# A new order of four engines' instructions in the steps of a delta-rule phase

## The edit

The loop over steps is turned for each engine, so that its body begins at another place of the same repeating list: TensorE and ScalarE begin later in the list (w1, w2, w3 stand where w0, w1, w2 stood), VectorE and GpSimd run from s = -1 with a wn1 = s + 1. Beyond this turn, neighbours change places. No instruction is added or dropped. The banks that `take` gives follow the new order of TensorE's program.

Here m, x and q are `m_lv`, `x_lv`, `q_lv` with the level, a stroke marks the second pair of a w, and c(i,h) is `c_half(8w1+i, h)`. Parts of the diff:

```diff
@@ TensorE
+                if 1 <= w1 < NW:
+                    c_half(8 * w1 + 3, 0)
+                if 0 <= w2 < NW:
+                    m_lv(2 * w2, 4)
+                if 1 <= w1 < NW:
+                    c_half(8 * w1 + 3, 1)
+                if 0 <= w2 < NW:
+                    x_lv(2 * w2, 4)
+                    q_lv(2 * w2, 4)
+                    kk(2 * w2 + 1, 1)
...
-                if 1 <= w0 < NW:
-                    c_half(8 * w0 + 3, 0)
-                    c_half(8 * w0 + 3, 1)
-                if 0 <= w1 < NW:
-                    m_lv(2 * w1, 4)
-                if 0 <= w2 < NW:
-                    o_prod(2 * w2 + 1, 1)
-                if 0 <= w1 < NW:
-                    kk(2 * w1 + 1, 1)
-                    q_lv(2 * w1, 4)
-                    x_lv(2 * w1, 4)
@@ ScalarE
+                    x_up(2 * w1, 3)
                     ktv_copy(2 * w1, 0)
-                    x_up(2 * w1, 3)
                     vscale(2 * w1, 0)
...
                 if 1 <= w1 < NW:
+                    silu(8 * w1 + 6)
                     silu(8 * w1 + 7)
@@ VectorE
                 if 0 <= w1 < NW:
                     masked(2 * w1, 6)
+                    rhs_(2 * w1, 0)
                     u_up(2 * w1, 6)
-                    rhs_(2 * w1, 0)
                     masked(2 * w1 + 1, 1)
@@ GpSimd
                     xreset(2 * w1 + 1)
+                    decay(2 * w1, 0)
                 if 1 <= w0 < NW:
                     square(w0, 2)
-                if 0 <= w1 < NW:
-                    decay(2 * w1, 0)
-                if 1 <= w0 < NW:
                     square(w0, 3)
```

More of the change, by code:

```diff
@@ L433, in pe_program @@
                 if 1 <= w1 < NW:
+                    c_half(8 * w1 + 1, 0)
+                    c_half(8 * w1 + 1, 1)
+                if 0 <= w2 < NW:
+                    m_lv(2 * w2, 2)
+                if 0 <= w3 < NW:
+                    ks(2 * w3 + 1, 1)
+                if 0 <= w2 < NW:
+                    ee(2 * w2 + 1, 1, 1)
+                    x_lv(2 * w2, 2)
+                    q_lv(2 * w2, 2)
+                if 0 <= w3 < NW:
+                    z_half(2 * w3 + 1, 1, 0)
+                    z_half(2 * w3 + 1, 1, 1)
@@ new lines, in pe_program @@
+                if 0 <= w2 < NW:
+                    m_lv(2 * w2, 3)
+                if 0 <= w3 < NW:
+                    vv(2 * w3 + 1, 1)
+                    ytr(2 * w3, 1)
+                if 1 <= w1 < NW:
+                    c_half(8 * w1 + 2, 0)
+                    c_half(8 * w1 + 2, 1)
+                if 0 <= w2 < NW:
+                    q_lv(2 * w2, 3)
+                    x_lv(2 * w2, 3)
+                    ktr(2 * w2, 0)
+                    gg(2 * w2, 0)
+                if 1 <= w1 < NW:
+                    c_half(8 * w1 + 3, 0)
@@ new lines, in pe_program @@
+                if 0 <= w2 < NW:
+                    m_lv(2 * w2, 4)
+                if 1 <= w1 < NW:
+                    c_half(8 * w1 + 3, 1)
+                if 0 <= w2 < NW:
+                    x_lv(2 * w2, 4)
+                    q_lv(2 * w2, 4)
+                    kk(2 * w2 + 1, 1)
+                if 0 <= w3 < NW:
+                    o_prod(2 * w3 + 1, 1)
+                if 1 <= w1 < NW:
+                    c_half(8 * w1 + 4, 0)
+                if 0 <= w3 < NW:
+                    s_prod(2 * w3 + 1, 1)
@@ new lines, in pe_program @@
+                if 0 <= w2 < NW:
+                    m_lv(2 * w2, 5)
+                if 1 <= w1 < NW:
+                    c_half(8 * w1 + 4, 1)
+                if 0 <= w2 < NW:
+                    z_half(2 * w2, 0, 0)
+                    z_half(2 * w2, 0, 1)
+                    q_lv(2 * w2, 5)
+                    x_lv(2 * w2, 5)
+                    z_half(2 * w2, 1, 0)
+                    z_half(2 * w2, 1, 1)
+                    m_lv(2 * w2, 6)
+                    ks(2 * w2, 0)
+                    ktr(2 * w2, 1)
+                    x0(2 * w2 + 1)
+                    q_lv(2 * w2, 6)
@@ new lines, in pe_program @@
+                if 0 <= w3 < NW:
+                    ytr(2 * w3 + 1, 0)
+                if 1 <= w1 < NW:
+                    css_one(w1, 0)
+                    c_half(8 * w1 + 5, 0)
+                    css_one(w1, 1)
+                if 0 <= w2 < NW:
+                    m_lv(2 * w2 + 1, 1)
+                    vv(2 * w2, 0)
+                if 1 <= w1 < NW:
+                    c_half(8 * w1 + 5, 1)
+                if 0 <= w2 < NW:
+                    q_lv(2 * w2 + 1, 1)
+                    x_lv(2 * w2 + 1, 1)
+                    s_prod(2 * w2, 0)
+                    gg(2 * w2, 1)
+                    gg(2 * w2 + 1, 0)
+                    m_lv(2 * w2 + 1, 2)
+                    o_prod(2 * w2, 0)
@@ new lines, in pe_program @@
+                if 1 <= w1 < NW:
+                    css_one(w1, 2)
+                    css_one(w1, 3)
+                if 0 <= w2 < NW:
+                    q_lv(2 * w2 + 1, 2)
+                    x_lv(2 * w2 + 1, 2)
+                if 1 <= w1 < NW:
+                    c_half(8 * w1 + 6, 0)
+                    c_half(8 * w1 + 6, 1)
+                if 0 <= w2 < NW:
+                    m_lv(2 * w2 + 1, 3)
+                if 0 <= w3 < NW:
+                    ytr(2 * w3 + 1, 1)
+                if 0 <= w2 < NW:
+                    ks(2 * w2, 1)
@@ L434, in pe_program @@
+                if 1 <= w1 < NW:
                     c_half(8 * w1 + 7, 0)
+                if 0 <= w2 < NW:
+                    q_lv(2 * w2 + 1, 3)
+                if 1 <= w1 < NW:
                     c_half(8 * w1 + 7, 1)
                 if 0 <= w2 < NW:
-                    q_lv(2 * w2 + 1, 3)
                     x_lv(2 * w2 + 1, 3)
+                    ktr(2 * w2 + 1, 0)
                     vv(2 * w2, 1)
@@ L446, in pe_program @@
                     ee(2 * w1, 0, 0)
+                    ee(2 * w1, 0, 1)
                 if 0 <= w2 < NW:
[L448 to L449 removed]
+                    q_lv(2 * w2 + 1, 4)
+                    x_lv(2 * w2 + 1, 4)
                 if 0 <= w1 < NW:
[L451 removed]
                     kk(2 * w1, 0)
[L453 to L457 removed]
                 if 0 <= w2 < NW:
@@ L461, in pe_program @@
                     m_lv(2 * w2 + 1, 5)
+                    s_prod(2 * w2, 1)
+                    gg(2 * w2 + 1, 1)
                 if 0 <= w1 < NW:
+                    ee(2 * w1, 1, 0)
                     ee(2 * w1, 1, 1)
@@ L535, in pe_program @@
[L535 to L552, removed]
@@ L830, in act_program @@
                 if 1 <= w1 < NW:
-                    tap3(8 * w1 + 7)
+                    silu(8 * w1 + 1)
+                    tap3(8 * w1 + 3)
+                if 0 <= w3 < NW:
+                    vcopy(2 * w3 + 1, 1)
+                if 0 <= w2 < NW:
+                    x_up(2 * w2, 4)
+                    gexp(2 * w2, 0)
+                if 0 <= w3 < NW:
+                    osquare(2 * w3 + 1, 1)
+                if 1 <= w1 < NW:
+                    tap3(8 * w1 + 4)
+                    silu(8 * w1 + 2)
+                if 0 <= w3 < NW:
+                    scopy(2 * w3 + 1, 1)
+                if 0 <= w2 < NW:
+                    x_up(2 * w2, 5)
+                    zsilu(2 * w2, 0)
+                    zsilu(2 * w2, 1)
+                if 1 <= w1 < NW:
+                    silu(8 * w1 + 3)
+                    silu(8 * w1 + 4)
+                if 0 <= w2 < NW:
+                    ktv_copy(2 * w2, 1)
+                    x_up(2 * w2 + 1, 0)
+                    vscale(2 * w2, 1)
+                if 0 <= w3 < NW:
+                    ycopy(2 * w3 + 1, 0)
+                if 0 <= w2 < NW:
+                    vcopy(2 * w2, 0)
+                if 1 <= w1 < NW:
+                    tap3(8 * w1 + 5)
+                if 0 <= w2 < NW:
+                    x_up(2 * w2 + 1, 1)
+                    gexp(2 * w2, 1)
+                if 0 <= w1 < NW:
+                    stats(w1)
+                if 0 <= w2 < NW:
+                    x_up(2 * w2 + 1, 2)
+                    scopy(2 * w2, 0)
+                    gexp(2 * w2 + 1, 0)
+                if 1 <= w1 < NW:
+                    tap3(8 * w1 + 6)
                 if 0 <= w3 < NW:
@@ L834, in act_program @@
                 if 0 <= w2 < NW:
+                    osquare(2 * w2, 0)
+                if 1 <= w1 < NW:
+                    tap3(8 * w1 + 7)
+                if 0 <= w2 < NW:
                     x_up(2 * w2 + 1, 3)
+                    ktv_copy(2 * w2 + 1, 0)
                     vcopy(2 * w2, 1)
@@ L849, in act_program @@
                     x_up(2 * w2 + 1, 4)
+                    ycopy(2 * w2, 0)
+                    osquare(2 * w2, 1)
+                    gexp(2 * w2 + 1, 1)
                 if 0 <= w1 < NW:
                     eexp(2 * w1, 1, 0)
[L852 to L856, removed]
                     eexp(2 * w1, 1, 1)
@@ L860, in act_program @@
                     scopy(2 * w2, 1)
+                    ktv_copy(2 * w2 + 1, 1)
                     vscale(2 * w2 + 1, 1)
@@ L874, in act_program @@
```

(178 more changed lines are left out.)

196 lines of the change are left out of this document (4 added, 192 removed).

## The program it belongs to

```python
proj = h @ w_in
qkv, z, b_logit, a_logit = split(proj)
qkv = silu(causal_depthwise_conv(qkv, conv_w))        # width 4
q, k = l2_normalize(q), l2_normalize(k)
g = cumsum(-exp(A_log) * softplus(a_logit + dt_bias)) # within a chunk
a_mat = strict_tril((beta*k) @ k.T * exp(g_i - g_j))
u, w = solve(I + a_mat, beta*v), solve(I + a_mat, beta*k*exp(g))
def step(s, ...):                                     # over chunks
    v_new = u_c - w_c @ s
    o_c = q_c @ s + qk_c @ v_new
    s = s * decay + k_c.T @ v_new
y = (rms_norm(o) * norm_w * silu(z)) @ w_out
```

## Where the time went without the edit

| | us |
|---|---|
| device time, median of 3 runs | 1703.58 |
| lowest and highest of the 3 | 1694.23, 1703.67 |
| profiled execution, slowest core (its own time, span) | 1700.0 |
| spans of the eight cores in it | 1685.6 to 1700.0 |
| busy in it: TensorE / VectorE / ScalarE / GpSimd | 1522.8 / 1048.9 / 1008.2 / 948.7 |

### One profiled run, no edit

One profiled execution on the slowest core, in us unless ns is written; L12 is line 12 of the kernel. 1 busy time (PEld: TensorE's weight loads), 2 busy tenths in 40 slices (PEclk: granted clock), 3 DMA queues, 4 the chain that ended last, 5 costly groups with the idle time before them and its releaser, 6 DMA issues.

```text
span 1700.0 us, 43338 instructions; the slowest of 8 cores (1685.6 to 1700.0 us)
## 1 busy us (share of the span) xinstructions
PE 1522.8 (90%) x13372; PEld 851.7 (50%) x13372; DVE 1048.9 (62%) x1657; ACT 1008.2 (59%) x2354; POOL 948.7 (56%) x1697
## 2 busy tenths in 40 slices
PE   2568899989999898899997789999999999999997
PEld 2335555556556555566555534444444444444443
DVE  2657888888888887888887525553444433444221
ACT  4758899899999899899998723441111111111211
POOL 5657877787777877777777422233433333333233
PEclk9889999999999999999999878889999999999999
DMA  8433100100000102100005054344432121211242
GB/s 197 92 51 51 27 3 3 27 3 2 3 2 3 27 3 33 21 3 2 3 4 94 8 137 125 124 124 85 82 58 50 26 51 26 51 25 26 87 156 104
DMA packets 33533, 84.74 MB, mean 50 GB/s; under 512 B 3872, under 2 KB 4128, under 8 KB 33312
## 3 DMA queue, kind: packets, MB, share of 16 engines
q0 software_dynamic: 20496, 37.82, 14.0%
q1 hardware_dynamic: 12816, 44.15, 8.0%
HBM read 103.00 MB, written 16.78 MB: 70 GB/s over the span
## 4 chain that ended last, share of the span: by engine, by line
PE 56%; ACT 16%; issue 12%; POOL 8%; DVE 5%; DMA 2%; POOLq 1%; ACTq 1%; DVEq 0%; SPq 0%
PE psum L219 54%; ACT L655 3%; ACT ex L655 3%; DVE cacc L1000 2%; ACT X L655 2%; PE psum L220 2%; ACT oj L655 1%; ACT yT L655 1%; ACT cacc L655 1%; DMA wn<-pre_norm_w 1%; ACT bv L655 1%; ACT vn L655 1%; POOL rk L1400 1%; POOL qd L1466 1%; POOL sq L1372 1%
## 5 line engine op out<-in xcount | busy, mean ns | idle before, releaser
L1000 DVE SCALAR_TENSOR_TENSOR cacc<-psum,gcw,cacc 128x512 f32<-128x512 f32 x384 | 283.8, 746 | 36.4 <-ACT cacc L655 25.8
L219 PE MATMUL psum<-yT,scwa 128*128 128x512 bf16 x1024 | 226.6, 384 | 1.5 <-ACT yT L967 1.5
L219 PE MATMUL psum<-yT,gw 128*128 128x512 bf16 x1024 | 222.3, 379 | 0.0
L655 ACT ACTIVATE scrB<-psum 128x512 f32<-128x512 f32 x64 | 38.2, 597 | 290.5 <-PE psum L219 290.5
L219 PE MATMUL psum<-hT,yT 128*128 128x512 bf16 x768 | 198.5, 405 | 4.5 <-POOLq L170 2.6
L1000 DVE SCALAR_TENSOR_TENSOR U<-psum,E_l,U 128x512 bf16<-128x512 f32 x192 | 143.2, 746 | 37.5 <-PE psum L219 36.3
L219 PEld LDWEIGHTS psum<-yT,scwa 128*128 128x128 bf16 x1024 | 101.2, 99 | 125.0 <-issue 14.9
L1001 DVE TENSOR_TENSOR sc_cu<-psum,scrA 128x512 f32<-128x512 f32 x64 | 44.3, 693 | 191.0 <-PE psum L219 188.0
L219 PEld LDWEIGHTS psum<-yT,gw 128*128 128x128 bf16 x1024 | 100.0, 98 | 121.0
L1001 DVE TENSOR_TENSOR Mb<-psum,mask 128x512 bf16<-128x512 f32 x192 | 131.8, 687 | 34.8 <-PE psum L219 34.5
L1000 DVE SCALAR_TENSOR_TENSOR sc_t<-sc_cu,sc_cw,sc_t 128x512 f32<-128x512 f32 x128 | 96.2, 751 | 72.8 <-POOL sc_t L1670 66.2
(11 more groups left out here) (167 smaller groups left out, 3550.8 us busy)
## 6 DMA issues: line engine op xcount, KB each, us to landing
xs<-x SPq DMA_DIRECT2D x16, 512.0 KB, 4.4
scwa<-w_sc POOLq DMA_DIRECT2D x32, 256.0 KB, 6.6
mid<-xs SPq DMA_DIRECT2D x16, 512.0 KB, 5.2
xs<-mid SPq DMA_DIRECT2D x16, 512.0 KB, 3.3
gw<-w_sc POOLq DMA_DIRECT2D x32, 256.0 KB, 6.6
out<-xs SPq DMA_DIRECT2D x16, 512.0 KB, 2.6
AQ<-x SPq DMA_DIRECT2D x8, 512.0 KB, 5.8
yT<-x SPq DMA_DIRECT2D x8, 512.0 KB, 6.0
```

The lines of the kernel that those rows point to most:

```text
L219: mm = lambda out, l, r, start=True, stop=True: e.matmul(out, lhsT=l, rhs=r, start=start, stop=stop)
L655: act = lambda out, i, f, **kw: e.activation(out=out, in_=i, func=f, **kw)
L1000: stt = lambda o, a, s, b, op0, op1: e.scalar_tensor_tensor(out=o, in0=a, scalar=s, in1=b, op0=op0, op1=op1)
```

## Expected

It took ScalarE, then TensorE, as near limits of the delta phase. Of about 36 us of waits within reach, a quarter to a third recovered gave about 10 us less: 1,693 us, range 1,664 to 1,714.

## Timing with the edit

Change in run time: -0.72%.

The changed kernel takes 1694.69 us (median), beside 1704.16 us for the kernel before in the same comparison. The ratio is 0.9928, 95% interval 0.9908 to 0.9948: faster by 0.7%. The ratio leaves out executions in which the cores of a die ran some per cent longer at a lower clock, so it is not that of the two medians, which are over all 20.

A forecast was written before the change was run, and what follows sets the result against it.

The forecast's parts named there:

- within 1%: Whole kernel: the case that the time changes by no more than 1% either way; chance 0.48.
- Same instructions, same table loads: Delta phase: instructions stay the same, and ScalarE's table loads stay six a step as Silu and Exp groups alternate as often.
- The ceiling: Delta phase: with ScalarE 92 to 96% busy, reordering saves at most some 3 us a step, about 50 us.
- The failed step: which wait pays: Delta phase: TensorE's waits for X and spl (26 us), a third of VectorE's before U; about 36 us within reach.
- The strongest way to the other side: Inversion: q before x delays ScalarE's copy of X by 0.4 us at half of twelve levels a step, up to 38 us.

## Review

### Why the prediction was right, and where its account was wrong

The forecast was 1693 us, within 1,664 to 1,714, about 10 us less than before, with "within 1%" as the likeliest case. Measured were 1694.69 us and a ratio of 0.9928. The sum was right; the path to it was not, so that the number came out as well as it did is largely luck.

- **Same instructions, same table loads.** It said that the instructions stay the same and that the Silu and Exp groups alternate as often. Right: 103 table loads of 1,283 ns in both profiles, ScalarE busy for 1008.2 and 1011.1 us.
- **The ceiling.** It said that ScalarE at 92 to 96% busy leaves at most 3 us in a step of 54 us, some 50 us over the phase. The whole gain stayed far inside this, but the bound was read from regular steps, and these gained nothing (the sixth took 53.5 us in both traces, five others 0.5 to 0.8 us more than before). All came from five longer steps and the drain; one of these steps lost 3.1 us (57.1 to 54.0).
- **The failed step: which wait pays.** It summed TensorE's waits for X and spl and a third of VectorE's wait for U, took 36 us for what was within reach, and expected a quarter to a third of it. VectorE's wait for U went up instead, from 17.5 to 33.0 us in 500 us, and TensorE's waits for X and spl, which did shrink, were replaced by waits for Mb, for rowsT and for ScalarE's copy of X (all of TensorE's waits in these 500 us: 41.1 us before, 42.5 after). The wait that paid was on the engine that the forecast called nearly full: ScalarE, held at one Exp by a late GpSimd. The forecast read its waits from 260 to 760 us, where this one came to 5.4 us; its two longest, 4.45 and 2.4 us, stand at 148 and 204 us, ahead of that stretch.
- **The main cause.** The new order puts one Exp of ScalarE, which writes the only `grow` buffer, behind other work; before, ScalarE stood still at it until a late GpSimd had read the buffer's old content. Rows of one step of the kernel before, core 0; GpSimd issues eight loads, ScalarE stands still, and then TensorE as well:

```profile
141.84 4.39 POOL L1320 DMA_DIRECT2D gw<-w_gdn  x8
...
143.03 0.84 ACT L655 ACTIVATE ex<-psum,brow 128x256 f32<-128x256 f32 x2
...
147.07 1.16 POOL L1466 TENSOR_TENSOR qd<-kq,grow 128x512 bf16<-128x512 bf16 x1
...
148.32 0.60 ACT L655 ACTIVATE grow<-psum 128x512 f32<-128x512 f32 x1 [4.45 <-POOL qd L1466]
...
149.17 0.59 PE L220 MATMUL psum<-ident,yb 128*128 128x128 bf16 x4 [3.43 <-ACT grow L655]
```

  The same place in the changed kernel:

```profile
141.60 4.35 POOL L1309 DMA_DIRECT2D gw<-w_gdn  x8
...
143.93 0.84 ACT L652 ACTIVATE ex<-psum,brow 128x256 f32<-128x256 f32 x2 [0.55 <-PE psum L219]
144.66 0.60 ACT L652 ACTIVATE X<-psum 128x512 bf16<-128x512 f32 x1
...
144.70 0.38 PE L220 MATMUL psum<-ident,yb 128*128 128x128 bf16 x4
...
147.41 1.16 POOL L1455 TENSOR_TENSOR qd<-kq,grow 128x512 bf16<-128x512 bf16 x1
148.66 0.60 ACT L652 ACTIVATE grow<-psum 128x512 f32<-128x512 f32 x1 [1.65 <-POOL qd L1455]
```

  GpSimd is as late and reads `grow` at the same time; but ScalarE does other work in between, the copy of X that the inversion needs among it. Over the phase this wait fell from 12.8 to 1.7 us, and TensorE's wait for the same Exp from 8.5 us in five waits to 1.1 in one. With this one Exp (and the matmul that feeds it) moved alone, the old kernel's delta phase ended 5.8 us earlier, out of 7.7 for the whole change (ratio 0.996); with it moved back alone, the changed kernel's phase ended 13.6 us later, and the kernel was slower than before (1.0033). A part of this is TensorE's clock, which fell behind such a wait and not with the Exp moved (last section). With the loads issued in other steps, the wait went with them: 1.3 us behind two loads, 3.4 behind six, 4.5 behind eight. The Trainium skill, "DMA: Bandwidth & Descriptors", section "SWDGE vs HWDGE vs iDMA", says that a DMA that changes the data type can only be issued from GpSimd; these loads turn f32 into bf16, and every one of them in the traces is GpSimd's; no run here tried another engine.
- **The strongest way to the other side.** It was that sending q before x delays the copy of X, up to 38 us. It counted half of twelve levels; the new order sends q ahead of x anew at three, and x ahead of q at a fourth, and it cuts four projections in halves, not five. In the new order the loss did not come: with TensorE's old inversion levels (whole projections, old x and q) put back, the phase ended 13.7 us later, not earlier. On the old lists there was a loss, but by another way: the new levels alone there cost 29.5 us (ratio 1.0153), not through ScalarE's wait for X (5.4 us, 10.7 before) but because ScalarE then waited 80.5 us, not 18.8, for the projections that arrived half by half. I changed both parts of the levels together, so which of them costs is not settled.
- **What the forecast had no term for.** The rest of the new order does not help by itself: without the late Exp the phase ended 5.9 us later than before, and beside that Exp it brought 1.9 us more. VectorE's and GpSimd's new lists with the old lists of the other two cost 37.7 us of phase. And a part of the measured 0.7% is the clock of the output projection, not the delta phase: a phase 7.7 us shorter is 0.45%, and executions at the same clock there differ by 8.8 and 9.3 us, 0.5%.
- **Open.** The 1.9 us between the late Exp alone and the full change (974.9 and 973.0 us) are within the scatter of the cores, and they are a difference of larger parts. The drain behind the last step went from 74.8 to 70.3 us with the full change and only to 74.4 with the late Exp alone; with that Exp moved back it was 71.3, so it is another move that shortens it, and none was tried. Against it, five of the steps grew by 0.5 to 0.8 us. On core 0, TensorE's wait for X in the drain, behind weight loads of GpSimd, fell from 3.4 to 1.8 us.

### What to carry to other kernels

Look in an in-order list for an instruction that waits for a late engine's buffer, and see what useful work stands behind it: a wait of 12.8 us in 880 was worth 5.8 us here, and larger totals (20 us ahead of the state's copy, 15 of them removed) were worth nothing, since another wait took their place. Look first at irregular steps, where one engine has extra duties such as issuing loads. And do not add up the gains of single moves in interleaved lists: of two parts that were each worth over 13 us inside the new order, one gained 5.8 us alone and the other cost 29.5. Judge an order by the end of its own stage, as a clock elsewhere can move the total by as much.

### What the runs showed of the hardware

- Issuing a weight load keeps GpSimd from its other work for about 0.55 us (eight took 4.39 us, four gate loads 2.25), and where another engine waits for GpSimd's next result they go into the step.
- A wait of TensorE can cost a second time, by its clock. In the kernel before, core 0, TensorE did nothing from 145.8 to 148.8 us, and for the next 3.4 us its granted clock (the third number from the right in these rows) was 0.51, that is the lower level, 1.2 GHz. The second stretch is shown for the kernel with the Exp moved alone too, where the clock stayed at 1.00:

```profile
145.80:148.80 3.00, 0.00 (x0) 0.00 (x0) 0.50 (x1) 0.48 (x1) 2.66 (x6) 0.99 1.11 164
148.80:152.20 3.40, 3.03 (x29) 2.65 (x30) 1.75 (x3) 3.40 (x15) 2.53 (x6) 0.51 1.03 133
```

```profile
148.80:152.20 3.40, 2.98 (x34) 1.75 (x32) 1.75 (x3) 1.14 (x6) 3.40 (x7) 1.00 1.11 136
```

  From 110 to 900 us a core was at the lower level for 15.4 us before, 3.4 with the Exp moved alone and 10.2 in the changed kernel (medians of eight). What one such stretch costs shows in the 12th step before: 55.8 us on core 0, which had none, 57.0 to 57.2 on the five cores with one, 58.3 on the two with twice its length. In the 5th it is 0.9 us, and in the 11th nothing. By an estimate from these steps, at 0.9 to 1.2 us each, the three or four stretches fewer a core would make 3 to 4 of the 5.8 us that the move gained; no run separates the clock from the waiting.
- In the output projection whole groups of cores ran at a granted clock of 0.81 for about 162 us and needed some 12 us more than the rest: cores 0 to 3 before, cores 0 and 1 after, cores 4 and 5 with the late Exp alone, none with the state's copy moved behind the copy of X. Core 1 and then core 2 of the changed kernel, 1030 to 1110 us:

```profile
1030.00:1110.00 80.00, 80.00 (x360) 35.91 (x359) 43.82 (x37) 32.27 (x63) 21.11 (x9) 0.81 0.40 118
```

```profile
1030.00:1110.00 80.00, 74.20 (x388) 34.64 (x393) 48.41 (x40) 33.86 (x69) 23.48 (x10) 1.00 0.42 132
```

  The Trainium skill, "TensorE: Matmul & The Clock Gate", Part 1, describes a limiter that takes a whole die to 13/16 of the clock once three of its cores run dense matmuls. The value agrees (0.81), and so does the stage. The extent does not: here two cores of a die were at 0.81 and the other two at 1.00 in the same stretch, and in one kernel none of eight was. The measurement decides; what sets it off was not found.
